# Index scores of a streaming encoder step: two 128-row products per key block, or three 64-row products on the two halves of TensorE

**Profiler page.** How to read it: one execution, slowest core, us unless ns; L and a number is a source line. 1 busy time by engine, 2 the same in 40 slices (tenths; PEclk the granted TensorE clock), 3 DMA queues, 4 the chain that set the end, 5 groups by cost and what they waited for, 6 DMA issues and landing times. The chain is left out here.

```text
span 3806.1 us, 49966 instructions
## 1 busy us (share of the span) xinstructions
PE 3499.4 (92%) x19049; PEld 2951.3 (78%) x19049; DVE 2090.7 (55%) x3655; ACT 1913.5 (50%) x3105; POOL 256.6 (7%) x452
## 2 busy tenths in 40 slices
PE   8997997995799699998999799999997999999998
PEld 6886876444688578887888688888886888799997
DVE  4334566686556477677666656555543443543334
ACT  2223564666466367786775355556553333332322
POOL 1000001000110110001000100011001000100000
PEclk9998998997899899999999899999998999999999
DMA  5547444662731422343332541111104323422211
GB/s 152 157 145 232 141 136 143 240 197 65 189 86 29 150 78 100 132 143 112 127 115 95 176 106 48 38 49 41 28 7 156 111 91 109 133 78 78 89 67 50
DMA packets 236384, 420.13 MB, mean 110 GB/s; under 512 B 33152, under 2 KB 134144, under 8 KB 227200
## 3 DMA queue, kind: packets, MB, share of 16 engines
q1 hardware_dynamic: 196192, 338.91, 27.7%
q0 software_dynamic: 15776, 66.96, 5.4%
q10 hardware_dynamic: 24192, 11.24, 1.2%
HBM read 336.34 MB, written 80.12 MB: 109 GB/s over the span
## 5 line engine op out<-in xcount | busy, mean ns | idle before, releaser
L1334 PE MATMUL rPV<-rV,rPTr 128*128 128x64 f32 (+1 forms) x2592 | 336.7, 271 | 0.7 <-ACT rPTr L1402 0.7
L1334 PEld LDWEIGHTS rPV<-rV,rPTr 128*128 128x128 f32 x2592 | 326.6, 192 | 9.7 <-issue 1.1
L1402 ACT ACTIVATE rPTr<-rTP 128x512 f32<-128x512 f32 (+1 forms) x360 | 189.4, 553 | 267.1 <-PE rTP L1323 264.7
L2535 ACT ACTIVATE gRU<-gUP 128x512 f32<-128x512 f32 (+1 forms) x64 | 41.6, 651 | 497.8 <-PE gUP L2375 497.8
L2375 PE MATMUL gUP<-gA_hi,gW_hi 128*128 128x320 f32 (+2 forms) x784 | 222.7, 334 | 7.8 <-DVE gW_lo L2577 6.1
L2375 PE MATMUL gUP<-gA_lo,gW_hi 128*128 128x320 f32 (+2 forms) x784 | 222.4, 333 | 0.0
L2375 PE MATMUL gUP<-gA_hi,gW_lo 128*128 128x320 f32 (+2 forms) x784 | 222.3, 333 | 0.0
L1386 ACT ACTIVATE rX<-rX,rmx 128x1168 f32<-128x1168 f32 (+7 forms) x128 | 210.1, 1641 | 23.3 <-DVE rmx L1453 23.3
L2375 PE MATMUL fUP<-fA_hi,fW_hi 128*128 128x512 f32 (+1 forms) x544 | 207.5, 381 | 14.5 <-DVE fW_lo L2577 11.2
L977 ACT ACTIVATE fajunk<-faS,fav 128x2064 int8<-128x2064 f32 (+4 forms) x120 | 205.3, 1711 | 11.8 <-DMA y<-fY 9.5
L2577 DVE TENSOR_TENSOR gW_lo<-gW_raw,gW_hi 128x2048 fp32r<-128x2048 f32 x72 | 166.8, 2337 | 76.2 <-ACT gW_hi L2477 76.2
(11 more groups left out here) (428 smaller groups left out, 8767.8 us busy)
## 6 DMA issues: line engine op xcount, KB each, us to landing
fW_raw<-w_up SPq DMA_DIRECT2D x32, 1024.0 KB, 5.0
fW_raw<-w_down SPq DMA_DIRECT2D x32, 1024.0 KB, 5.0
gW_raw<-w_up SPq DMA_DIRECT2D x32, 1024.0 KB, 5.0
gW_raw<-w_down SPq DMA_DIRECT2D x32, 1024.0 KB, 5.0
qT<-qOUT SPq DMA_DIRECT2D x40, 512.0 KB, 3.5
sKB<-cache_kb SPq DMA_DIRECT2D x8, 2048.0 KB, 11.1
sVB<-cache_vb SPq DMA_DIRECT2D x8, 2048.0 KB, 8.2
kT<-ktz ACTq DMA_DIRECT2D x17, 640.0 KB, 4.3
```

Of the source, the lines that this page charges most:

```text
L1334: mm = pe.matmul(pv[:, 0:size], PTr[n % 3][:, j - 4 * k, :], V[:, j, a:a + size], start=(j == 0), stop=(j == blk[t] - 1))
L1402: act.activation(PTr[n % 3][:, 0:size, :], TP[bank_use[("p", n)] % 2][:, 0:size, :], ACT.Copy).then_inc(s_pt, 1)
L2535: act.activation(RU[:, 0:nt * P].rearrange("p (n w) -> p n w", n=n), UP[f % 2][:, 0:n, 0:width], ACT.Relu).then_inc(s_ru, 1)
```

**Old kernel.**

- Median of 3 runs: 3811.37 us (3805.15 to 3817.94)
- Span of the profiled execution: 3806.1 us
- PE busy over the span: 3499.4 us (92%)
- DVE, ACT busy over the span: 2090.7 us (55%), 1913.5 us (50%)
- Index-score matmuls (`qLG`), line 619: 344, first start 384.7 us, last 639.1 us
- Load of `KI` (line 545): one DMA, issued at 316.2 us, landed 13.8 us later

**Computes.**

```python
# qi: (B, T, H_I=4, D_IDX=64), ki: (B, L, 64), wi: (B, T, 4)
rel = jax.nn.relu(jnp.einsum('bqhd,bld->bqhl', qi, ki).astype(f32) * (D_IDX ** -0.5))
score = jnp.einsum('bqhl,bqh->bql', rel, wi.astype(f32) * (H_I ** -0.5))
adm = kchunk[None, :] <= qchunk[:, None]
score = jnp.where(adm[None], score, -jnp.inf)
_, sel = lax.top_k(score, k_top)
```

**Change tried.**

`KI` now holds the high part (`u` = 0) and the low part (`u` = 1) of the keys side by side in the free dimension. The even blocks of 512 keys lie in partitions 0 to 63 and the odd blocks in 64 to 127; the last 16 keys lie in partitions 0 to 63. A unit is three rounds of products (high query by high key, high by low, low by high), and each round has one matmul with 64 rows for each of the unit's two blocks: the even block on the upper half of the array's rows, the odd block on the lower. The product of the two low parts is no longer formed. `KI` is loaded by six DMAs instead of one.

```diff
+    KEY_COLS = L + PKEYS - SEQ
...
-        KI = sb("KI", [P, PKEYS], F32R)
+        KI = sb("KI", [P, 2, KEY_COLS], F32R)
...
-            sp.dma_start(KI[:, :].bitcast(F32), kT[:, 1, 0:PKEYS]).then_inc(s_ki, 16)
+            for u in range(2):
+                src = kT[u * DH:(u + 1) * DH, 1, 0:SEQ].rearrange("d (k r c) -> r d k c", r=2, c=512)
+                for row in range(2):
+                    sp.dma_start(KI[row * DH:(row + 1) * DH, u, 0:L].bitcast(F32)
+                                 .rearrange("d (k c) -> d k c", c=512), src[row]).then_inc(s_ki, 16)
+                sp.dma_start(KI[0:DH, u, L:KEY_COLS].bitcast(F32), kT[u * DH:(u + 1) * DH, 1, SEQ:PKEYS])\
+                    .then_inc(s_ki, 16)
...
-                    pe.wait_ge(s_ki, 16)
+                    pe.wait_ge(s_ki, 16 * 6)
...
-                for b in range(k * L, min(k * L + L, n_of[t]), 512):
-                    size = min(512, n_of[t] - b)
-                    for v in range(2):
-                        mm = pe.matmul(LG[:, u % 2, b - k * L:b - k * L + size], QI[j % QIS][:, h, v, :],
-                                       KI[:, b:b + size], start=(v == 0), stop=(v == 1))
+                for v, (qv, kv) in enumerate(((0, 0), (0, 1), (1, 0))):
+                    for row in range(2):
+                        b = k * L + row * 512
+                        size = min(512, n_of[t] - b)
+                        if size <= 0:
+                            continue
+                        d = slice(row * DH, row * DH + DH)
+                        mm = pe.matmul(LG[:, u % 2, row * 512:row * 512 + size], QI[j % QIS][d, h, qv, :],
+                                       KI[d, kv, k * 512:k * 512 + size], start=(v == 0), stop=(v == 2))
                 mm.then_inc(s_il, 1)
```

**Effect.** Change in run time: +0.57%.

The changed kernel takes 3833.29 us (median of 4 runs, 3831.41 to 3835.08) against 3809.24 us for the kernel before; the ratio is 1.0057, with a 95% interval of 1.0046 to 1.0069. That is 24 us slower. The granted clock of TensorE, averaged over the span, is the same (0.965 after, 0.964 before).

A forecast was written before the change was run, and what follows sets the result against it. The prediction took TensorE to bound the index-score stage. It summed 3811.4 - 6.5 (columns) + 24 (changes of mode) to about 3829 us, and predicted 3828 us, range 3802 to 3868 us.

The forecast's parts named there:

- Three rounds of half-array pairs for two whole-array matmuls a block (columns): Index-score matmuls on TensorE: about 68.5 us before, 62.0 us after, a gain of 6.5 us at the most.
- 200 changes of mode: Between whole-array and half-array work, two per unit: up to 0.16 us each, estimated 0.12 us, 24 us in all.
- Waits of the scores' matmuls for the ReLU: Score matmuls before the change: ScalarE's ReLU holds them up by only 5.4 us; no term in the sum.
- TensorE bounds the stage: Stage with the index scores: PE busy 209.5 of 215 us, so the scores' TensorE cost goes almost whole into the time.
- The halves run side by side: Score rounds: each costs what its longer block costs; if not side by side, 34 us more and near 3870 us.
- The new load of the keys costs nothing: Load of KI in six parts: has over 50 us to spare and costs nothing.

**Why the time rose by 24 us, and where the prediction stood.**

The main cause: every change between matmuls on the whole array and matmuls on half arrays costs TensorE 0.18 us, the change of the kernel brings 200 of them (into and out of each of 100 units of score matmuls, a unit being one tile of queries, one head and up to 1,024 keys), and the stage has no slack on TensorE. With the same rounds put on the whole array (three matmuls with 128 rows for each unit, no half arrays, the odd blocks left out) the kernel took 3810.7 us, against 3833.3 with half arrays and 3809.2 before (3810.2 beside that run). The entry step of a unit is the time from the last projection matmul's start to the unit's first; the exit step is the time from the first projection matmul's start behind it to the next. Summed over the 100 units, entry steps, units and exit steps, less the waits for the ReLU, are 35.3 us longer with half arrays than in that variant: 35.3 / 200 = 0.18 us for a change. The account of the stage, from the same sums for the three kernels (the columns' term is the variant on the whole array less the kernel before, and waits are the entry steps' time beyond their usual length, 6.8 us before and 1.1 after):

| Term | Predicted | Measured |
|---|---|---|
| Three rounds of half-array pairs for two whole-array matmuls a block (columns) | -6.5 us | -6.0 us |
| 200 changes of mode | +24 us (0.12 each) | +35.3 us (0.18 each) |
| Waits of the scores' matmuls for the ReLU | not counted | -5.7 us |
| Sum | +17.5 us | +23.6 us; the stage by its first and last starts 352.3 - 328.9 = 23.4 us, the medians 24 us |

**TensorE bounds the stage: right.** PE was busy for 209.5 of 215 us before and for 214.1 after; all that the scores' matmuls grew by came out in the time.

**The halves run side by side: right.** A unit of six half-array matmuls takes 0.90 us, and one with only the three of the upper half takes 0.90 us too. The Trainium skill, "TensorE: Matmul & The Clock Gate", Part 3 (The mechanism), says that matmuls on different row groups of the array overlap. The trace agrees: the second of each pair cost nothing that it shows.

**The gain is small for lack of columns: right.** Three rounds in place of four matmuls save much only where both blocks of a unit are long: two blocks of 512 columns went from 0.93 us to 0.71 in the variant on the whole array. With a short second block there is nothing to save (512 and 16 columns: from 0.61 to 0.71), and where a block stands alone, three matmuls replace two (272 columns: from 0.25 to 0.38). Over all units 6.0 us are left, 0.16% of the kernel, so that even free changes of mode would have brought next to nothing.

**A change of mode costs 0.12 us: the mis-sized term.** The prediction bounded it by what a matmul lasts beyond its pace, 0.16 us, and took 0.12. It measures 0.18. The bound left out that a change hits twice. The first matmul of the new mode starts 0.10 us late (0.33 us after the last start, at a pace of 0.23), and the start after the first round in the new mode comes late again, seen behind a unit as 0.34 us where 0.23 is the pace. The weight loads are late at the same places: in the kernel before they start one matmul ahead, and at each change in the kernel after, the first load starts with its own matmul, behind 0.36 us without any load. The Trainium skill, "TensorEngine Tiling (Array Packing)", Key Properties, says that changing the tiling mode drains TensorE. This trace agrees on the place, and its price is the 0.18 us. Whether the array empties fully, and how much of the price is the late weight load, can't be said: by the records, whose ends are modelled, the next mode starts 0.07 us before the last matmul ends.

**The changes are the cause, not the count of matmuls.** With two units issued in one go (57 bursts for 100, the same matmuls) the changed kernel took 3825.2 us, 8.1 us less, although its matmuls waited 7.6 us more for the ReLU: 15.7 us for the 86 changes that went, 0.18 for each. The kernel before took 3815.5 us with the same bursts, so the distance between the two fell from 24 to 9.7 us. In the variant on the whole array all the rounds stay and the cost goes. And with three matmuls a unit either way, a full unit takes 0.71 us on the whole array and 0.89 us on the upper half alone.

**The waits for the ReLU were left out of the sum.** A slower TensorE meets ScalarE's ReLU later, and its weight loads' waits for it fell from 9.4 to 4.7 us; the quicker variant on the whole array waits for 14.7 us. Counted by the entry steps, this term gave back 5.7 us and covered half of what the change of mode had been priced too low by, 11.3 us. So the sum came 6 us short (17.5 us against 23.6) and the predicted 3828 us 5 us, with one error partly hiding the other: that it is so close is in part luck.

**The new load of the keys costs nothing: right.** Its six parts are issued between 312.4 and 324.2 us and land at most 12.2 us after issue; the first score matmul starts at 380.8 us.

**What to carry to other kernels.**

Count the changes between whole-array and half-array matmuls before counting rows saved: here one costs 0.18 us, three quarters of the 0.23 us of a whole matmul of 512 columns. The cost falls with the number of changes: two units in one go took the loss from 24 to 9.7 us. So put the work on half arrays into long blocks of its own and not between whole-array matmuls, and give both halves equally long work; whether longer blocks than two units would turn this kernel's loss into a gain, no run here shows. When the engine that sets the pace gets slower, its waits for the others shrink and hide part of the cost; price an edit by starts on the timeline, and the waits apart from it.

**What was not expected of the hardware.**

With three half-array matmuls for each unit and no partner on the lower half (3853.3 us, 3840.5 us in the profiled run), placed among whole-array matmuls of 128 columns, the granted clock fell to 0.50 (1.2 GHz) from about 649 us to the end of the stage at 670 us, while PE was busy for 10.0 of 10 us. With the partners present it stayed at 1.00 from 640 to 660 us and fell only where the stage ends, at 661.4 us (0.68 on average from 660 to 670). From the first eviction of that last group to its last high-by-high matmul the stage took 48.8 us (669.0 - 620.2) instead of 39.6 (661.4 - 621.8). The other three runs of this kernel took 3851 to 3860 us, 11 to 19 us more than the profiled one, and have no trace. Two of them had a lower mean granted clock than the profiled run (0.956 and 0.957 against 0.960), which would fit a longer time at the low clock; the third had 0.960, too, and its 11 us are not explained. The kernel before with bursts of two lost about 3 us to the low clock, too, but behind waits of about 2 us; here no wait stands ahead of the fall. What it was about the stretch that took the clock down stays open; the runs show only that it fell when the lower half's matmuls were taken away.
